# PEER routing: TensorE moves expert indices and gates into the partition quarters, the gather ring starts 64 bytes earlier, and the stages are dealt anew

### What does this kernel compute?

```python
def block(xb):                                   # 128 tokens
    q = (xb @ wq).reshape(128, 8, 2, 128)        # 8 heads, 2 halves
    s = jnp.einsum('thpd,hpkd->thpk', q, sub_keys)
    s1, i1 = lax.top_k(s[:, :, 0], 16)
    s2, i2 = lax.top_k(s[:, :, 1], 16)
    cand = (s1[..., :, None] + s2[..., None, :]).reshape(128, 8, -1)
    cid = (i1[..., :, None] * 128 + i2[..., None, :]).reshape(128, 8, -1)
    best, pos = lax.top_k(cand, 16)
    ids = jnp.take_along_axis(cid, pos, axis=-1).reshape(128, -1)   # 128 experts a token
    gate = jax.nn.softmax(best, axis=-1).reshape(128, -1)
    act = gelu(jnp.einsum('tkd,td->tk', u_tab[ids], xb))
    return jnp.einsum('tk,tkd->td', gate * act, v_tab[ids])
```

### What was edited?

`STAGES` gives the searches and mixers other last steps. `iota_f`, 64 bytes a partition, is allocated behind the ring and not ahead of it. VectorE now forms the index in one instruction for the whole group, and the gate in another, both with the tokens on the partitions (`sel`). TensorE multiplies blocks of the identity with them, 16 products for a group, and so brings both into the quarter layout in one PSUM bank; VectorE copies the bank into `ids` and into `gate`. The bank comes from the queue of 6 that all other products share. TensorE's `to_quarters` stands in its program just ahead of the place at which a group of heads is due.

```diff
-STAGES = [("route", -1, -1), ("mix", 0, -3), ("route", 0, 13), ("mix", 1, 42), ("route", 1, 74), ("mix", 2, 102),
-          ("route", 2, 125), ("mix", 3, 152), ("route", 3, 185), ("mix", 4, 208), ("mix", 5, 247), ("route", 4, 267),
-          ("route", 5, 302), ("mix", 6, 330), ("mix", 7, 374), ("route", 6, 395), ("route", 7, 420)]
+STAGES = [("route", -1, -1), ("mix", 0, -3), ("route", 0, 13), ("mix", 1, 41), ("route", 1, 70), ("mix", 2, 97),
+          ("route", 2, 123), ("mix", 3, 150), ("route", 3, 179), ("mix", 4, 200), ("mix", 5, 238), ("route", 4, 266),
+          ("route", 5, 297), ("mix", 6, 320), ("mix", 7, 360), ("route", 6, 394), ("route", 7, 424)]
...
-        iota_f = sb("iota_f", [TOPK])
         uv = [sb(f"uv{i}", [2, D]) for i in range(RING)]
...
         y_half = sb("y_half", [D // 2])
+        iota_f = sb("iota_f", [TOPK])
         st_later = sb("st_later", [5])
...
+            def to_quarters(n, g):
+
+                a, z = GROUPS[n][g]
+                mine, quads = slice(TOPK * a, TOPK * z), TOPK // 4 * (z - a)
+                free, freed = queue.pop(next(k for k, (_, e) in enumerate(queue) if e is None or e[0] not in HELD))
+                if freed is not None:
+                    pe.wait_ge(*event(*freed))
+                queue.append((free, ("weighed", n, g)))
+                bank_of[n, f"chosen{g}"] = free
+                pe.wait_ge(chosen_rows, chosen(n, g))
+                for j in range(4):
+                    into = free[:, 2 * quads * j:2 * quads * j + 2 * quads].rearrange("p (w k) -> p w k", w=2)
+                    for q in range(4):
+                        made = mm(into[32 * q:32 * q + 32, :, :], ident[:, 32 * j:32 * j + 32],
+                                  sel[:, :, mine].rearrange("p w (k q) -> p q w k", q=4)[:, q, :, :], start=True, stop=True)
+                made.then_inc(moved, 1)
...
                 normed_rows(0)
                 for i in range(4):
                     spread(0, 0, i)
+                at(0.12)
...
-            def route(n, at):
+            def route(n, move):
+                waiting = [(z / PH - 0.01, g) for g, (_, z) in enumerate(GROUPS[n])] if n >= 0 else []
+
+                def at(f):
+                    while waiting and waiting[0][0] <= f:
+                        place, g = waiting.pop(0)
+                        move(place)
+                        to_quarters(n, g)
+                    move(f)
...
                 elif n + 1 < NCH and KIND[n + 1] != "second":
                     inputs(Chunk(n + 1), at)
+                at(1)
...
-                    here = slice(TOPK // 4 * a, TOPK // 4 * z)
-                    blocks = [(q, j, slice(32 * q, 32 * q + 32), slice(32 * j, 32 * j + 32)) for q in range(4) for j in range(4)]
-                    for q, j, into, of in blocks:
-                        places = [sel[of, part, mine].rearrange("p (s q) -> p q s", q=4)[:, q, :] for part in range(2)]
-                        last = V.scalar_tensor_tensor(ids[n % 2][into, j, here], places[0], float(KEYS), places[1],
-                                                      ALU.mult, ALU.add)
-                    last.then_inc(routed, 1)
+                    link(V.scalar_tensor_tensor(sel[:, 0, mine], sel[:, 0, mine], float(KEYS), sel[:, 1, mine], ALU.mult, ALU.add))
                     dve.wait_ge(gate_exp, chosen(n, g))
                     link(V.tensor_reduce(st[:, here4], best[:, heads4, :], AX, ALU.add))
                     link(V.reciprocal(st[:, here4], st[:, here4]))
+                    V.tensor_tensor(sel[:, 1, mine].rearrange("p (h k) -> p h k", k=TOPK), best[:, heads4, :],
+                                    by_head(st[:, here4], TOPK), ALU.mult).then_inc(chosen_rows, 1)
+                    piece(2)
+                    here, quads = slice(TOPK // 4 * a, TOPK // 4 * z), TOPK // 4 * nh
+                    dve.wait_ge(moved, chosen(n, g))
+                    chosen_bank = bank_of[n, f"chosen{g}"][:, 0:8 * quads].rearrange("p (j w k) -> p w j k", j=4, w=2)
+                    V.tensor_copy(ids[n % 2][:, :, here], chosen_bank[:, 0, :, :]).then_inc(routed, 1)
                     if later_of_two(n):
                         dve.wait_ge(diag_made, TURNS * (n - 1))
-                    for q, j, into, of in blocks:
-                        last = V.tensor_tensor(
-                            gate[n % 2][into, j, here].rearrange("p (h k) -> p h k", k=TOPK // 4),
-                            best[of, heads4, :].rearrange("p h (k q) -> p h q k", q=4)[:, :, q, :],
-                            st[of, here4].unsqueeze(2).broadcast_to([P // 4, nh, TOPK // 4]), ALU.mult)
-                    last.then_inc(weighed, 1)
+                    V.tensor_copy(gate[n % 2][:, :, here], chosen_bank[:, 1, :, :]).then_inc(weighed, 1)
                     dve.wait_ge(weighed, chosen(n, g))
                     chosen_turns[0] = TURNS * n + (TOPK // 4 * z if z < PH else TURNS)
-                    piece(2)
```

More of the change, by code:

```diff
@@ L393, in build @@
         S = {e: sem(e) for e in per_chunk}
+        chosen_rows, moved = sem("chosen_rows"), sem("moved")
         gate_in, gate_exp, routed, weighed = sem("gate_in"), sem("gate_exp"), sem("routed"), sem("weighed")
@@ L412, in event @@
         def event(name, n, i=0):
+            if name == "weighed":
+                return weighed, chosen(n, i)
             if n in JOINT and name in TOGETHER:
```

### What does the profiler show before the change?

One profiled execution on the slowest core, in us unless ns is written; L12 is line 12 of the kernel. 1 busy time (PEld: TensorE's weight loads), 2 busy tenths in 40 slices (PEclk: granted clock), 3 DMA queues, 4 the chain that ended last, 5 costly groups with the idle time before them and its releaser, 6 DMA issues.

```text
span 3102.6 us, 38073 instructions
## 1 busy us (share of the span) xinstructions
PE 2078.3 (67%) x12752; PEld 1219.0 (39%) x12752; DVE 2194.0 (71%) x6289; ACT 1163.5 (38%) x3516; POOL 1189.6 (38%) x1030
## 2 busy tenths in 40 slices
PE   8876777967745869956688677676678643354333
PEld 7763565635601557623356255333346300000000
DVE  5587747687599657597956986787855999545454
ACT  2335324353325343354442342445333333223222
POOL 0123433334343333334533443344533434444442
PEclk9988797978856888977889679877789755555555
DMA  8399999999999999999999999999999999999998
GB/s 350 151 354 390 420 419 403 421 421 416 407 421 360 384 420 406 421 384 421 408 421 421 406 420 420 418 420 419 421 397 420 399 384 399 421 422 421 421 422 347
DMA packets 176211, 1240.38 MB, mean 400 GB/s; under 512 B 22032, under 2 KB 22288, under 8 KB 26640
## 3 DMA queue, kind: packets, MB, share of 16 engines
q0 software_dynamic: 147456, 1073.81, 84.0%
q1 hardware_dynamic: 24912, 158.48, 12.6%
q10 hardware_dynamic: 3648, 5.66, 0.5%
HBM read 1233.68 MB, written 4.19 MB: 399 GB/s over the span
## 4 chain that ended last, share of the span: by engine, by line
DMA 34%; DVE 29%; PE 24%; ACT 6%; issue 5%; POOL 1%; ACTq 0%; another core or an unknown queue 0%; POOLq 0%; DVEq 0%
DMA uv<-uv_tab,ids 28%; DVE uv L1480 12%; PE bank L676 8%; DMA wbuf<-w 6%; PE bank L582 5%; PE bank L668 4%; PE bank L683 2%; DVE area L1571 2%; DVE ids L1882 2%; DVE area L1816 2%; DVE gate L1891 1%; POOL uv L554 1%; DVE area L1812 1%; ACT diag L1072 1%; PE bank L789 1%
## 5 line engine op out<-in xcount | busy, mean ns | idle before, releaser
L554 POOL DMA_INDIRECT uv<-uv_tab,ids x1024 | 1189.0, 1161 | 1883.5 <-PE bank L582 1564.1
L1480 DVE CUSTOM_DVE_ANT_0 uv<-uv,h 128x1024 f32<-128x1024 f32 x1024 | 1236.6, 1223 | 625.3 <-DMA uv<-uv_tab,ids 612.3
L582 PE MATMUL bank<-uv,diag 128*32 128x512 f32 x4096 | 746.3, 814 | 745.4 <-ACT diag L1072 732.3
L1066 ACT ACTIVATE gelu<-dots 128x2 f32<-128x2 f32 x512 | 104.1, 203 | 1396.2 <-DVE dots L1480 1367.1
L582 PEld LDWEIGHTS bank<-uv,diag 128*32 128x32 f32 x4096 | 93.5, 123 | 1155.7 <-ACT diag L1072 1083.1
L676 PE MATMUL bank<-actT,wbuf 128*128 128x128 f32 x2176 | 291.5, 299 | 68.2 <-DMA wbuf<-w 36.4
L676 PEld LDWEIGHTS bank<-actT,wbuf 128*128 128x128 f32 x2176 | 280.9, 213 | 107.5 <-issue 68.3
L1072 ACT ACTIVATE diag<-gated,gelu 128x32 f32<-128x32 f32 x1024 | 273.6, 314 | 59.1 <-ACT gelu L1066 0.8
L1061 ACT ACTIVATE gated<-smalls,gate 128x32 f32<-128x32 f32 x1024 | 266.8, 309 | 11.2 <-issue 11.2
L668 PE MATMUL bank<-wbuf,actT 128*128 128x256 f32 x832 | 218.0, 421 | 33.1 <-DMA wbuf<-w 24.0
L668 PEld LDWEIGHTS bank<-wbuf,actT 128*128 128x128 f32 x832 | 172.0, 212 | 101.7 <-issue 46.2
(11 more groups left out here) (259 smaller groups left out, 2127.0 us busy)
## 6 DMA issues: line engine op xcount, KB each, us to landing
wbuf<-w SPq DMA_DIRECT2D x122, 1024.0 KB
uv<-w SPq DMA_DIRECT2D x20, 1024.0 KB, 19.5
uv<-uv_tab,ids POOLq DMA_INDIRECT x1024
acc<-x SPq DMA_DIRECT2D x8, 512.0 KB
y<-y_half ACTq DMA_DIRECT2D x64, 64.0 KB
rowbuf<-x SPq DMA_DIRECT2D x5, 512.0 KB
actT_ahead<-x SPq DMA_DIRECT2D x3, 512.0 KB
keys_sb<-keysT ACTq DMA_DIRECT2D x1, 1024.0 KB, 13.6
```

The source lines that it names most:

```text
L554: nc.gpsimd.indirect_dma_start(out=uv[i % RING][:, :, :].rearrange("p z d -> p (z d)"), out_offset=None, in_=uv_tab, in_offset=bass.Indire ...
L582: made = mm(sums[n][half][o:o + 32, :], diag[:, i % DIAGS, :], uv[i % RING][:, 1, 512 * z:512 * z + 512], start=False, stop=(quad == QUADS ...
L1066: A(gelu[:, step % 2, :], dots[:, d0:d0 + 2], ACT.Gelu).then_inc(S["gelu"], 1)
L1480: V.tensor_tensor_reduce(out=u, in0=u, in1=h2[half][:, j, :], scale=1.0, scalar=0.0, op0=ALU.mult, op1=ALU.add, accum_out=dots[:, i % DOTS ...
```

### How fast was the old version?

| | |
|---|---|
| median of 3 runs | 3104.4 us (3103.68 to 3105.83) |
| profiled execution, own time | 3104.38 us |
| its span | 3102.6 us |
| busy: TensorE, VectorE, ScalarE, GpSimd | 67%, 71%, 38%, 38% |
| moved by DMA | 1240.38 MB, mean 400 GB/s |
| of that, gathers | 1073.81 MB, 84.0% of 16 engines' span |
| chain that ended last | DMA 34%, VectorE 29%, TensorE 24%, ScalarE 6% |
| on that chain | gathers 28%, dots (L1480) 12%, ids (L1882) 2%, gate (L1891) 1% |

### Did it help?

Change in run time: -1.1%.

The changed kernel takes 3068.55 us (median of 4 runs, 3067.45 to 3071.03) against 3104.04 us before, a ratio of 0.9887 with a 95% interval of 0.987 to 0.9904. The profiled execution took 3067.45 us, its span is 3065.7 us.

A forecast was written before the change was run, and what follows sets the result against it. The prediction took transfers to bound the kernel, at 421 GB/s with the DMA engines full. From 3104 us it took about 34 for dips given back, nothing for the ring's address, making 3070 us, between 3030 and 3098.

The forecast's parts named there:

- VectorE's relief: Replacing VectorE's quarter copies takes about 100 us off VectorE, giving back 30 to 41 us, about 34 in the sum.
- the moved tile: Moving the ring by 64 bytes was priced at nothing in the likeliest case, since no row shows another start.
- The last slice of the transfers: Last of the page's slices of the transfer rate: 13 of the 156 us lost were put there.
- its own price for a per cent of rate: One per cent on the transfer rate would be worth another 29 us; it widened the lower side of the range.
- The dips: Slices between the first four and the last: 61 us lost, ring late behind VectorE's searches, half to two thirds given back.
- the dip that the forecast pointed to near 2.5 ms: One of the worst dips, 384 GB/s with VectorE nearly full, said to cost 7 us.
- the 100 forecast: VectorE's busy time: copies of 122.6 us replaced by instructions of 18 us, so about 100 us leave, some 13 a chunk.
- The start: First group's indices wait for gate and TensorE, but 16 copies of about 160 ns go; start stays within about 2 us.
- The strongest way to be slower: TensorE waits for VectorE's search, ring rows free later: two microseconds for 25 groups, dips unclosed, about 3150 us; slower 0.11.

### Why was the prediction right in time and wrong in its parts?

The forecast was 3070 us and the kernel takes 3068.55 us. The direction and the size hold, but the sum was made of the wrong terms: 34 us were to come from VectorE's relief and nothing from the moved tile, and the runs show about 12 and 24. That the sum came out within 2 us is luck. (The last slice of the transfers, which the forecast gives as 13 us lost, lost 13.6.)

**The main cause is the start of the ring rows (the place in SBUF to which a gathered row is written), which the forecast priced at nothing.** With the 64-byte tile `iota_f` moved behind the ring and nothing else changed, the kernel took 3082.15 us instead of 3105.73; with everything but that it took 3093.39 us, and with it 3068.55. So the address gives 24 to 25 of the 35 us. The mechanism is the rate of the gathers: in undisturbed stretches 421 GB/s became 427, and a gather of 1 MB lands about every 2.45 us and not every 2.49. The forecast reasoned that no row shows another start, which was true, and then took zero as the likeliest price; its own price for a per cent of rate, 29 us, was of the right order and stood only in the range. The Trainium skill bears on this: its page "DMA: Bandwidth & Descriptors", section "How a descriptor splits into AXI transactions", has transfers split at 256-byte boundaries, with extra beats where a descriptor does not start on one. It speaks of bytes that are read ahead of the start; here the place that is written to was moved, on which it says nothing. The trace shows the same boundary: with the ten buffers at different starts, gathers into those at 0 and 256 bytes past a multiple of 512 took 2.45 us, into the others 2.47 to 2.49. It does not show the same size: if that section's count held for the written side, a row of 8192 bytes that starts 64 bytes past a boundary would need 258 beats and not 256, an estimate of 0.8%, where ten gathers in a row took 24.85 us and not 24.54, 1.3%. Why the start counts stays open.

**A faster rate is not paid out in full.** At the plateau rates the bytes need 2946 us before and 2905 us with the new start, 41 us less, but the address alone gave 24 us. The stretches in which VectorE is nearly full don't go faster with the transfers: with the tile moved alone, those that had run at 360 and 384 GB/s ran at 357 and 386. So the time lost against the higher plateau grew from 156 to 181 us.

**The dips: that VectorE's relief pays was right, its size and place were not.** The forecast held that in the dips, the stretches in which the rate falls below the plateau, the ring is late because dots queue behind searches on VectorE, and that relief there would give back 30 to 41 of 61 us. TensorE's move of the indices and gates and the new stages together gave 12 us with the tile left ahead of the ring (3093.39 against 3105.73), and 14 us with it behind (3068.55 against 3082.15, with intervals that just touch). With the tile behind and the old stages the move by itself gave 15 us (3067.07 against 3082.15, clear of the intervals). Half to two thirds of the dips was a guess; the measured share is 12 of 61 us. And the dip that the forecast pointed to near 2.5 ms, 384 GB/s with VectorE busy 74.90 of 77.5 us, was closed by the stages: with the new stages and VectorE's own copies the transfers ran at 426 GB/s there, with the move and the old stages at 406. A full VectorE does not make a dip by itself either: in the kernel before, the slice (a 40th of the span) ahead of the one at 360 GB/s ran at 421 with VectorE busy 75.62 of 77.6 us, and the one behind it at 384 with VectorE busy 48.60 (VectorE is the third pair of numbers, the rate the last number):

```profile
853.20:930.80 77.60, 31.10 (x132) 3.43 (x136) 75.62 (x278) 20.67 (x78) 33.86 (x29) 0.50 1.01 421
...
1008.30:1085.90 77.60, 62.10 (x379) 41.57 (x377) 48.60 (x99) 26.17 (x90) 26.86 (x24) 0.87 0.97 384
```

How much of a dip the queue on VectorE explains stays open.

**Where VectorE's relief went.** Its busy time fell by 116.6 us, more than the 100 forecast, but 88.7 us came back as waits for TensorE's products that bring the indices, up to 19.2 us each. Those over 4 us are all in the searches of chunks 0, 1 and 3. By the kernel's program these are the searches beside which TensorE also has the next chunks' input projections, and during these waits of 8 to 19 us the trace has TensorE busy nearly throughout, mostly with products with the weights. The search of chunk 5, the fourth of this kind, waited up to 3.5 us, and those of chunks 2, 4, 6 and 7, which have no such projections beside them, 0.83 us or less. The place in the program counts as well: under the old stages one wait of chunk 6 was 11.5 us. A kernel with the move in the last four chunks only waited 18.3 us for these products and took 3065.51 us, no more than the changed one: the relief in the first four chunks is not shown to be worth anything.

**The stages** were not priced apart. With the move and the old stages the kernel took 3067.07 us, so the new ones give nothing that is clear of the noise beside the move. They shift the lost time: of 40 slices of the span, the 5th to the 20th lose 50 us against 39, the 21st to the 36th 8 us against 24. Whether they help without the move stays open (3074.44 against 3082.15 us, with intervals that overlap).

**The start** was right: the first gather was issued at 134.90 us before and at 134.06 us after, within the 2 us allowed. What the forecast left out are the next groups of the same search: behind the first gather GpSimd's waits for indices came to 26.2 us where they had been 3.9, and the third slice fell from 354 to 338 GB/s, some 3 us; with VectorE's copies kept in the first four chunks it was at 361.

**The strongest way to be slower** was that TensorE would wait for VectorE's search, at two microseconds for each of the 25 groups, and so free the ring later. The wait came, at about its price: TensorE waited 61.1 us for the indices and gates, 2.4 us a group. But the time did not rise. Nor did VectorE's 88.7 us of waits raise it: leaving the move out of the first four chunks took 70.4 us of waits away and put 58.9 us of copies in their place.

### What carries over to other kernels?

Where transfers bound a kernel, look at the address at which every row of a big transfer lands before its engines are tuned: 64 bytes of a small tile ahead of the ring cost 1.4% of the rate and 24 us here, and a multiple of 256 bytes was enough. Work that is moved from a full engine to another can come back as a wait: where TensorE was itself busy with other products, VectorE waited for it about as long as its copies had taken (70.4 us of waits against 58.9 us of copies in the first four chunks). And a total that comes out as forecast does not show that its terms were right: each part, undone by itself, does.

### What did the runs show of the hardware that was not expected?

- A gather of 128 rows of 8 KB from HBM into SBUF lands every 2.45 us where rows start at a multiple of 256 bytes in SBUF, and every 2.47 to 2.49 us at the six other multiples of 64 up to 448. Which of the six it is matters little.
- It holds buffer by buffer: in one queue and one execution, gathers into aligned buffers took 2.45 us between gathers into unaligned ones that took up to 2.49.
- VectorE's dots took 1223 ns on average at either start, so of the two only the transfers depend on it.
